# Loading the first activations by features and the first weight block by halves, ahead of the tables

### Which function is being tuned?

```
def retention(x, w_in, w_out):
    B, T, _ = x.shape
    H, dk, dv, C = RET_HEADS, RET_QK_DIM, RET_V_DIM, RET_CHUNK
    ...
    proj = x @ w_in
    q, k, v, gate = jnp.split(proj, [RET_QK, 2 * RET_QK, 2 * RET_QK + RET_V], axis=-1)
    q = _rope(q.reshape(B, T, H, dk).astype(jnp.float32))
    k = _rope(k.reshape(B, T, H, dk).astype(jnp.float32)) * (dk ** -0.5)
    ...
```

### What was edited?

x is also handed over by features (`x_columns`). It is loaded in two halves of four feature tiles, in turn with the two halves of the first weight block, into buffers that the split reads directly, so the transposes of x are gone. The rows of x, which a later residual sum needs, are loaded behind block 8. The rotation table is issued when the first weight half has landed, and the two other tables when the whole first block has. Block 0 is multiplied half by half, its two results in two PSUM banks. Five matmuls on zeros (128 x 512, float32) stand ahead of it on TensorE. The waits for the tables, and the Silu that needs one of them, move behind the first eight blocks.

```diff
--- before.py
+++ after.py
@@ -86,6 +86,7 @@
     FIRST_BLOCK[_name] = _n
     _n += _count
 ADA_SLOTS = 3
+FIRST_BANK = (2, 0)
 SPECTRUM_BANK = (4, 7, 5, 4, 7, 5, 6, 7)
 
 SLOT_OF, LANDING = [], []
@@ -372,6 +373,7 @@
         split_ready = sem("split_ready")
         split_free = sem("split_free")
         consts_in = sem("consts_in")
+        first_half, x_rows_in, warm_ready = sem("first_half"), sem("x_rows_in"), sem("warm_ready")
         x_in = [sem(f"x_in{t}") for t in range(TT)]
         aux_names = ["gates_out", "router", "ret_consts", "bias_consts", "rows_out", "hyena_in", "ctx_in",
                      "n_mask", "fourier_in", "final_g"]
@@ -381,7 +383,7 @@
         ln_in = sem("ln_in")
         out_done = sem("out_done")
 
-        TR = [("x0", 4), ("ret0", 4), ("ret1", 4), ("x1", 4), ("x2", 4), ("att", 4), ("x3", 4), ("m0", 4), ("mc", 4),
+        TR = [("ret0", 4), ("ret1", 4), ("x1", 4), ("x2", 4), ("att", 4), ("x3", 4), ("m0", 4), ("mc", 4),
               ("conv", 4), ("nat", 2), ("m1", 4), ("m2", 4), ("m3", 4)]
         CUT = [("x0", 4), ("ret0", 4), ("ret1", 4), ("x1", 4), ("x2", 4), ("att", 4), ("x3", 4), ("m0", 4),
                ("mc", 4), ("hy", 4), ("nat", 2), ("m1", 4), ("m3", 4)]
@@ -515,10 +517,16 @@
                     load(stage, n + k, at, item)
 
 
-            for t in range(TT):
-                sp.dma_start(x_tok[:, t, :], a["x"][t * P:(t + 1) * P, :]).then_inc(x_in[t], 16)
-            for b in range(24):
+            for half in range(2):
+                k = slice(4 * half, 4 * half + 4)
+                sp.dma_start(mod_tmp[:, k, :], a["x_columns"][:, k, :]).then_inc(x_in[half], 16)
+                c = slice(half * HALF, half * HALF + HALF)
+                sp.dma_start(raw(0)[:, c], rows[:, 0, c]).then_inc(landed[0] if half else first_half, 16)
+            for b in range(1, 24):
                 load("ret_in", b)
+                if b == 8:
+                    for t in range(TT):
+                        sp.dma_start(x_tok[:, t, :], a["x"][t * P:(t + 1) * P, :]).then_inc(x_rows_in, 16)
             for b in range(8):
                 load("ret_out", b)
             load_glu("ffn0", 5, True)
@@ -582,10 +590,11 @@
 
         @block.gpsimd
         def _(pool):
+            pool.wait_ge(first_half, 16)
+            pool.dma_start(r_rope, a["rope"]).then_inc(aux["ret_consts"], 16)
+            pool.wait_ge(landed[0], 16)
             pool.dma_start(sq[:, :, :], a["squares"]).then_inc(consts_in, 16)
             pool.dma_start(cols[:, :], a["cols"]).then_inc(consts_in, 16)
-            pool.wait_ge(landed[0], 16)
-            pool.dma_start(r_rope, a["rope"]).then_inc(aux["ret_consts"], 16)
             pool.wait_ge(landed[2], 16)
             pool.dma_start(r_decay, a["decay"]).then_inc(aux["ret_consts"], 16)
             pool.dma_start(router_w[:, :, :], a["w_router_2"].rearrange("(k p) e -> p k e", p=P)
@@ -744,8 +753,6 @@
             def transposes(stage, src, chunks, first_bank=0, ready=None):
 
                 for t in range(TT):
-                    if stage == "x0":
-                        pe.wait_ge(x_in[t], 16)
                     if ready:
                         pe.wait_ge(x_ready.sem, x_ready.after(ready, t))
                     for q in range(chunks // 2):
@@ -972,19 +979,30 @@
                 last.then_inc(ada_turned, 1)
 
 
-            pe.wait_ge(consts_in, 32)
-            transposes("x0", x_tok, KD, first_bank=4)
-            for b in range(8):
+            pe.wait_ge(warm_ready, 1)
+            for _ in range(5):
+                mm(ps[:, 7, :], work[:, 0, 0:P], work[:, 0, 0:BANK], start=True, stop=True)
+            pe.wait_ge(proj_saved.sem, PROJ_BASE["ret_in"] + 1)
+            for half in range(2):
+                w = [None, None]
+                w[half] = [v.rearrange("p (k w) -> p k w", k=4) for v in half_block("ret_in", 0, half)]
+                for f in range(2):
+                    for k in range(4 * half, 4 * half + 4):
+                        if f == 0 and k % 2 == 0:
+                            pe.wait_ge(fm_saved.sem, fm_saved.after("x0", k // 2))
+                        last = mm3(ps[:, FIRST_BANK[f], 0:T], column_tile(w, k, slice(f, 256, 2)), x_all(k),
+                                   k == 0, k == KD - 1)
+                last.then_inc(split_free, 1)
+            for b in range(1, 8):
                 w = cut_block("ret_in", b)
                 g = PROJ_BASE["ret_in"] + b
                 pe.wait_ge(proj_saved.sem, g + 1)
                 for f in range(2):
                     for k in range(KD):
-                        if b == 0 and f == 0 and k % 2 == 0:
-                            pe.wait_ge(fm_saved.sem, fm_saved.after("x0", k // 2))
                         last = mm3(ps[:, 2 + g % 6, f * T:(f + 1) * T], column_tile(w, k, slice(f, 256, 2)), x_all(k),
                                    k == 0, k == KD - 1)
                 last.then_inc(split_free, 2)
+            pe.wait_ge(consts_in, 32)
             tok_tiles = [lambda k, t=t: x_tile(k, t) for t in range(TT)]
 
             def ret_scores(h):
@@ -1644,11 +1662,12 @@
                 ins.then_inc(act_step, 1)
                 act.wait_ge(act_step, steps[0])
 
-            def ahead(stage, n, at=HERE, halves=(0, 1)):
+            def ahead(stage, n, at=HERE, halves=(0, 1), first=False):
 
                 b = FIRST_BLOCK[stage] + n + AHEAD
-                act.wait_ge(landed[SLOT_OF[b]],
-                            at.plus(LANDING[b], 32 if b < FIRST_BLOCK["moe"] else 16, 112))
+                if not first:
+                    act.wait_ge(landed[SLOT_OF[b]],
+                                at.plus(LANDING[b], 32 if b < FIRST_BLOCK["moe"] else 16, 112))
                 for h in halves:
                     m = 2 * (b) + h
                     act.wait_ge(split_free, at.plus(m + 1, 12, 84))
@@ -1804,19 +1823,32 @@
                     ahead(stage, n + 1, at, (0,))
 
 
-            act.wait_ge(consts_in, 32)
-            nc.scalar.activation(silu_c[:, :, :].rearrange("p k c -> p (k c)"), col("c", 0, 16), ACT.Silu
-                                 ).then_inc(ada_ready, 1)
-            ahead("ret_in", -2)
-            save_fm("x0", 4, first_bank=4)
+            for half in range(2):
+                act.wait_ge(x_in[half], 16)
+                for q in (2 * half, 2 * half + 1):
+                    nc.scalar.activation(x_hi[:, 2 * q:2 * q + 2, :], mod_tmp[:, 2 * q:2 * q + 2, :], ACT.Copy
+                                         ).then_inc(fm_hi.sem, 1)
+                if half == 0:
+                    act.wait_ge(first_half, 16)
+                    ahead("ret_in", -2, halves=(0,), first=True)
+            ahead("ret_in", -2, halves=(1,))
             ahead("ret_in", -1)
 
             g0 = PROJ_BASE["ret_in"]
             for b in range(8):
                 ahead("ret_in", b)
                 act.wait_ge(split_free, used("ret_in", b))
+                if b == 0:
+                    nc.scalar.activation(r_raw[:, 0, 0, :], ps[:, FIRST_BANK[0], 0:T], ACT.Copy)
+                    nc.scalar.activation(r_raw[:, 0, 1, :], ps[:, FIRST_BANK[1], 0:T], ACT.Copy
+                                         ).then_inc(proj_saved.sem, 1)
+                    continue
                 nc.scalar.activation(r_raw[:, b, :, :].rearrange("p f t -> p (f t)"), ps[:, 2 + (g0 + b) % 6, :],
                                      ACT.Copy).then_inc(proj_saved.sem, 1)
+
+            act.wait_ge(consts_in, 32)
+            nc.scalar.activation(silu_c[:, :, :].rearrange("p k c -> p (k c)"), col("c", 0, 16), ACT.Silu
+                                 ).then_inc(ada_ready, 1)
 
             def y_roots(h):
 
@@ -2235,6 +2267,7 @@
                 dve.wait_ge(dve_step, steps[0])
 
 
+            V.memset(work[:, 0, 0:BANK], 0.0).then_inc(warm_ready, 1)
             V.memset(stat[:, 5:6], 0.0).then_inc(split_free, SPLIT)
             V.memset(stat[:, 6:7], 0.0).then_inc(silu_done.sem, 1)
             V.memset(stat[:, 7:8], 0.0).then_inc(h_cut.sem, 1)
@@ -2313,6 +2346,8 @@
                                            ALU.mult, ALU.add).then_inc(x_ready.sem, 1)
 
                 dve.wait_ge(tile_summed.sem, tile_summed.after(stage))
+                if stage == "ret_out":
+                    dve.wait_ge(x_rows_in, 32)
                 add(0)
                 moment(0)
                 if by_tile:
@@ -2631,7 +2666,6 @@
                     in_last()
 
 
-            dve.wait_ge(consts_in, 32)
             b_ada = cols[:, COL_AT["b_ada"]:COL_AT["b_ada"] + 96].rearrange("p (l f) -> p l f", l=4)
 
             def save_modulation(hl, part, first=0, end=24, bank=None):
@@ -2648,11 +2682,14 @@
                 ins.then_inc(ada_saved, 1)
                 dve.wait_ge(ada_saved, part)
 
-            dve.wait_ge(ada_ready, 1)
-            ahead("ret_in", -2)
-            save_fm("x0", 4, first_bank=4)
+            for half in range(2):
+                for q in (2 * half, 2 * half + 1):
```

(9 more changed lines are left out.)

### What did one profiled run look like?

One profiled execution on the slowest core, in us unless ns is written; L12 is line 12 of the kernel. 1 busy time (PEld: TensorE's weight loads), 2 busy tenths in 40 slices (PEclk: granted clock), 3 DMA queues, 4 the chain that ended last, 5 costly groups with the idle time before them and its releaser, 6 DMA issues.

```text
span 2448.3 us, 35271 instructions
## 1 busy us (share of the span) xinstructions
PE 2398.7 (98%) x12646; PEld 2025.8 (83%) x12646; DVE 1919.3 (78%) x2284; ACT 1480.9 (60%) x1808; POOL 108.7 (4%) x157
## 2 busy tenths in 40 slices
PE   8999999999989999999999999999999999999998
PEld 8787889999977788887788878888888888888886
DVE  6667876555578687487897489999999999999998
ACT  4455443555554444465544368787878787878786
POOL 0000000000010001131110000000000000000000
PEclk9999999999999999999999999999999999999999
DMA  6446765656567653585896269898989899999995
GB/s 257 162 178 222 257 242 182 192 167 165 162 148 278 258 206 101 121 126 167 309 375 240 91 251 372 340 367 339 369 343 365 343 365 347 362 350 358 355 354 231
DMA packets 101809, 637.63 MB, mean 260 GB/s; under 512 B 12282, under 2 KB 13749, under 8 KB 33680
## 3 DMA queue, kind: packets, MB, share of 16 engines
q1 hardware_dynamic: 81216, 561.26, 61.0%
q0 software_dynamic: 20496, 75.01, 12.2%
HBM read 630.65 MB, written 1.14 MB: 258 GB/s over the span
## 4 chain that ended last, share of the span: by engine, by line
PE 90%; DVE 6%; ACT 2%; issue 1%; DMA 0%; DVEq 0%; SPq 0%; ACTq 0%
PE ps L730 27%; PE ps L732 26%; PE ps L731 26%; PE ps L880 1%; DVE w_lo L2250 1%; PE ps L967 1%; PE ps L1109 1%; ACT w_hi L1655 1%; PE ps L1251 1%; PE ps L754 1%; PE ps L1136 1%; PE ps L1120 1%; PE ps L1494 1%; ACT hid L2055 1%; DVE h_lo L2964 1%
## 5 line engine op out<-in xcount | busy, mean ns | idle before, releaser
L2250 DVE TENSOR_TENSOR w_lo<-raw,w_hi 128x1024 fp32r<-128x1024 f32 x721 | 877.0, 1231 | 408.0 <-ACT w_hi L1655 381.7
L1655 ACT ACTIVATE w_hi<-raw 128x1024 fp32r<-128x1024 f32 x721 | 755.6, 1059 | 622.9 <-PE ps L732 616.3
L730 PE MATMUL ps<-w_hi,x_hi 128*128 128x512 f32 (+1 forms) x1936 | 742.3, 383 | 8.5 <-DVE x_lo L2267 4.0
L732 PE MATMUL ps<-w_hi,x_lo 128*128 128x512 f32 (+1 forms) x1936 | 725.8, 375 | 0.0
L731 PE MATMUL ps<-w_lo,x_hi 128*128 128x512 f32 (+1 forms) x1936 | 724.9, 374 | 0.0
L730 PEld LDWEIGHTS ps<-w_hi,x_hi 128*128 128x128 f32 x1936 | 365.3, 189 | 91.8 <-issue 17.8
L732 PEld LDWEIGHTS ps<-w_hi,x_lo 128*128 128x128 f32 x1936 | 365.3, 189 | 67.0
L2250 DVE TENSOR_TENSOR w_lo<-big,w_hi 128x1024 fp32r<-128x1024 f32 x336 | 404.3, 1223 | 19.7
L731 PEld LDWEIGHTS ps<-w_lo,x_hi 128*128 128x128 f32 x1936 | 365.8, 189 | 61.9 <-issue 1.2
L1655 ACT ACTIVATE w_hi<-big 128x1024 fp32r<-128x1024 f32 x336 | 357.8, 1065 | 96.2 <-PE ps L732 96.2
L730 PE MATMUL ps<-w_hi,h_hi 128*128 128x512 f32 x760 | 297.3, 391 | 1.2
(11 more groups left out here) (417 smaller groups left out, 2132.5 us busy)
## 6 DMA issues: line engine op xcount, KB each, us to landing
raw<-in_stream SPq DMA_DIRECT2D x361, 1024.0 KB, 4.8
big<-in_stream SPq DMA_DIRECT2D x168, 1024.0 KB, 4.8
big<-in_w_ada POOLq DMA_DIRECT2D x48, 1024.0 KB, 7.6
big<-bias_rows POOLq DMA_DIRECT2D x16, 384.0 KB, 6.5
n_rows<-in_na_rpb POOLq DMA_DIRECT2D x32, 96.0 KB, 5.9
ln_gb<-in_ln_gain POOLq DMA_DIRECT2D x4, 512.0 KB, 5.7
ln_gb<-in_ln_bias POOLq DMA_DIRECT2D x4, 512.0 KB, 6.9
ln_gb<-gate_rows POOLq DMA_DIRECT2D x4, 512.0 KB, 4.7
```

The source lines that it names most:

```text
L730: mm(dst, lhs[0], rhs[0], start=start, stop=False)
L732: return mm(dst, lhs[1], rhs[0], start=False, stop=stop)
L1655: nc.scalar.activation(w_hi[:, m % SPLIT, :], raw(SLOT_OF[b])[:, h * HALF:(h + 1) * HALF], ACT.Copy).then_inc(hi_ready, 1)
L2250: V.tensor_tensor(w_lo[:, m % SPLIT, :], raw(SLOT_OF[b])[:, h * HALF:(h + 1) * HALF], w_hi[:, m % SPLIT, :].bitcast(F32), ALU.subtract).th ...
```

### How fast was the old version?

| | before |
|---|---|
| time, median of 3 runs | 2449.62 us (2448.68 to 2449.68) |
| span of the profiled execution | 2448.3 us |
| PE busy | 2398.7 us (98%) |
| DVE busy | 1919.3 us (78%) |
| ACT busy | 1480.9 us (60%) |
| chain that ended last | PE 90%, DVE 6%, ACT 2%, issue 1% |

### What happened to the run time?

Change in run time: +0.16%.

| | after |
|---|---|
| time, median of 20 runs | 2453.51 us (2450.65 to 2456.81) |
| the kernel before beside it, median of 20 runs | 2449.52 us (2447.16 to 2454.09) |
| ratio of after to before | 1.0016 (95% interval 1.001 to 1.0023) |
| span of the profiled execution, its own time | 2451.7 us, 2453.52 us |
| PE busy | 2401.7 us (98%) |

The account below looks back on a forecast made before the run. The first 30 us were held bound in turn by data arrival, weight splitting and TensorE. Of 6 us gained, the decay table's gate at block 2 leaves about 1: 2449.6 - 1.0 = 2448.6 us, range 2444.6 to 2450.6.

Parts of the forecast that it names:

- The early start: In the first 30 us: the first product starts near 8.3 in place of 14.38 us, some 6 us earlier.
- The wait at block 2: At block 2: VectorE still waits for the decay table; TensorE ends block 1 near 19.9 us, then idles 5 us.
- The table's arrival: Ahead of block 2: decay table issued near 15.8 us as before, its 7.7 us flight shorter by about 1 us.
- The clock: In the 5 us idle before block 2: TensorE may lose its clock, about 3 us lost: 2451.6 us.
- The sum: Whole kernel: block 2 starts near 24.9 us, so about 1 of the 6 us gained is kept: 2448.6 us.

### Why the kernel became slower, and where the prediction was wrong

The forecast was 2448.6 us, about 1 us faster; measured were 2453.51 against 2449.52 us. Two terms of its sum failed. It put the fall of TensorE's clock at nothing, and that cost 2.5 us. And it let block 2, the third weight block, start 1.0 us earlier than before, and it started 1.2 us later.

**The main cause.** VectorE waits for the decay table before it splits block 2, although it needs the table only after all eight blocks. Before the change TensorE was busy with block 1 during that wait. After it, TensorE is done with block 1 some 4 us earlier and stands idle for 5.10 us; in the idle its clock falls to half. With the wait moved to the table's first use, the changed kernel took 2446.85 us against 2450.17 for the kernel before, 0.9985 of it (0.9976 to 0.9994), where the change alone stands at 1.0016 (1.001 to 1.0023). The same move in the kernel before gave 0.9997 (0.9988 to 1.0006).

**The early start: right, some 1 us too large.** The first product was put near 8.3 us, 6 earlier; it came at 9.47, 4.9 earlier, and 0.6 of that went into a wait ahead of block 1. Most of the missing 1.2 us lies in the loads, which the prediction had land near 6 us: with the same halves laid out in one piece in DRAM, in one run, the first product started at 8.51, against 9.41 to 9.47 in the three traces without. What the early start is worth by itself shows with the wait moved to the table's first use: VectorE reaches block 4 at 29.05 us, 4.1 ahead of the kernel before (33.17) and 3.4 ahead of the kernel before with the same move (32.45). The measured times differ by 3.3 us (2446.85 against 2450.17). Which part of the change, the order, the halves or the missing transposes, gives how much of this was not tried.

**The wait at block 2: right.** The prediction said that the table still holds up block 2, that TensorE would wait about 5 us for it, and so that nearly all of the gain would go. The idle was 5.10 us.

**The table's arrival: wrong in sign.** The prediction had the table issued near 15.8 us as before, and landed 1 us earlier because block 3 would be partly gone by then. It was issued at 16.61 us, 0.8 later, took 8.1 us in place of 7.7, and let VectorE go on 1.2 us later, at 24.72 against 23.51. Why is open. The earlier splitting of block 1 also asks for block 4 earlier, and from the table's issue to VectorE's restart the queue of the weights (q1) moved 1.61 MB after the change and 1.28 before, beside GpSimd's queue (q0). The queues, with packets, MB and their share of the 16 engines' time, before and after:

```profile
q0 software_dynamic: 325, 1.29, 52.6%
q1 hardware_dynamic: 172, 1.28, 42.9%
```

```profile
q0 software_dynamic: 350, 1.37, 51.7%
q1 hardware_dynamic: 229, 1.61, 48.0%
```

The Trainium skill, in DMA: Bandwidth & Descriptors, under Issuing engines are not separate DMA queues, says that transfers of all issuing engines run on the same 16 DMA engines and interleave. The trace agrees: after the change the two queues took 51.7% and 48.0% of the 16 engines' time in this stretch. But the bytes of the weights don't account for the flights. With the first loads made faster and the table issued at 15.57 us, it took 9.2 us beside the same 1.61 MB. In the changed kernel with the wait moved, it took 8.2 us beside 1.98 MB. In the kernel before with the wait moved, it took 5.7 us and landed near 20.7, though the loads up to there are those of the kernel before, which took 7.7: two executions with the same loads differ by more than the 1.2 us. What does hold is that all four traces with the early start have the table there between 24.7 and 24.9 us, later than both traces without it. No run took the traffic away, and none moved the table's issue by itself.

**The clock: seen, but held for unlikely.** The prediction named the fall of the clock as the way to a slower kernel, priced it at 3 us, and left it out of its sum and the time it leads to, 2451.6 us, out of its range (2444.6 to 2450.6). This is the larger of the two failed terms. Behind the idle the granted clock is 0.50, and the 27 matmuls from 27.18 to 33.01 us stand 0.21 us apart. At the usual 0.12 they would take 3.3 us in place of 5.8, so 2.5 us are lost. With zero products in the idle stretch, and the wait as long as it was, the clock stayed at 1.00, and VectorE was at block 4 2.3 us earlier. The Trainium skill, in TensorE: Matmul & The Clock Gate, under What's actually happening, has an idle array fall to 1.2 GHz and a busy one run at 2.4. The rows agree: 0.50 behind the idle, 1.00 where it was filled.

**The sum.** Block 2 starts at 27.18 in place of 25.98 us, 1.2 us later, and the clock costs 2.5: 3.7 us. At block 4 the traces differ by 3.7, the medians by 4.0. The prediction had -1 and 0 for these two terms. It gave 0.83 to a time within 0.2% of the kernel before, and the measured 0.16% lies in there; but it lies on the slow side, where the forecast was a gain, so it was the width of the band that made this come true, and not the mechanism.

### What carries over to other kernels?

When a start is moved ahead, look for the next wait that was hidden behind the work which now ends earlier; a wait that ends when the work does (the low parts of block 2 were ready at 25.87 us here, and TensorE took it up at 25.98) can take the whole gain. Put a wait where its data is first used: this one line showed no gain before the change (0.9997 of the kernel before, 0.9988 to 1.0006) and 0.3% with it (1.0016 to 0.9985 of the kernel before). And count a new idle stretch of TensorE as long as this one, 5.10 us, twice, once as the delay and once as the slow matmuls behind it (1.2 and 2.5 us here).

### What was not expected of the hardware?

Reading half of each row, 4 KB out of every 8 KB, held the first loads to 209, 188 and 254 GB/s in the fourth, fifth and sixth microsecond; with the same halves in one piece, in one run, these were 360, 361 and 381. Two more runs with the halves of rows lie between 209 and 283. The DMA engines counted as busy in both layouts (0.80 to 1.06).

The granted clock in the records reads 1.00 from the start of the program, although TensorE is slow there. The ten passes of the first zero products took 6.61 us from 1.45 on, and 6.27 to 7.62 in the other runs that have them; ten such passes on an array that had been at work took 4.45. Before the change, the 16 transposes of x took 3.61 us, and 16 transposes between 140 and 170 us took 1.91. So at the start the record doesn't tell what the durations do. That it is the clock that stretches them there is read from the durations alone; no run shows it in another way.
